# Two passes, main tokens first, over resident weights at the joints between layers

## The diff under test

At the three joints the kernel runs the main tokens' half ahead of the context's. Tiles 0 and 1 of the out projection stay as they were. Tiles 2 to 7 run their main columns first and their context columns afterwards, over the same weights, for which three more slots are laid into the attention's memory (`xhi`, `xlo`). The main tokens' sum and root come behind the first context tile; their residuals and squares run beside the other context tiles. The next layer's first three tiles run over the main columns as the norm delivers them, with the context's residual and its squares and sums between them; in layers 1 and 2 three more tiles follow with main columns alone, and the context columns of the six tiles come last, again over held weights. In layer 3 only three tiles are treated so, and they have no context columns. GpSimd adds no residuals any more, and the parked tensors are written in two parts. The diff, cut to its core:

```diff
+    XH, XL = (sb([P, NS, SLOT], F32R, x, sE) for x in ("xhi", "xlo"))
...
+    WSLOT = [(WH[:, i, :], WL[:, i, :]) for i in range(NS)] + [(XH[:, i, :], XL[:, i, :]) for i in range(NS)]
...
+    def give(m):
+        i = slot_of[m][0]
+        if i < NS or m < wt["six"]:
+            slots.append((i, [(pe, ("w", m))]))
...
+    class Two:
+        def __init__(self, n, wide, nk, rhs, sx, sc, stay=True):
+            self.n, self.stay = n, stay
+            self.main_tiles = [Tile(nk, rhs, sx, XSEG, 0) for _ in range(n)]
+            self.ctx_tiles = [Tile(nk, rhs, sc, CSEG, 0) for _ in range(n)]
+            self.steps = [(i, k) for k in range(nk) for i in range(wide)] + [(i, k) for i in range(wide, n) for k in range(nk)]
+        def main(self, i, k):
+            g = self.main_tiles[i]
...
+            block(g, k)
+            stage("product", g, k)
+        def context(self, i, k):
+            g = self.ctx_tiles[i]
...
+            m, c = g.blocks[k] = self.main_tiles[i].blocks[k]
...
+            stage("product", g, k)
+            if c == SLOT - P:
+                give(m)
...
+    def cross(before, l, first, leave, n):
...
+        for k in range(2):
+            stage("fetch_x", q, k, 0, T, att_end)
+            play(tile_stages(KD, H, src, SEGS, lambda g, k=k: out_evac(q, k, g, att_end, ja, sums), warm=() if k else [(None, 9)]))
+        last = Two(6, 0, KD, H, src, src)
+        for i, k in last.steps:
+            last.main(i, k)
+            if k == KD - 1:
+                stage("fetch_x", q, 2 + i, 0, T, att_end)
+                pump()
+                out_evac(q, 2 + i, last.main_tiles[i], att_end, ja, sums)
...
+        rest(0)
+        bx = root(NC_, T)
+        stage("rstd", [root_of(NC_, T, bx)])
+        banks.drop(*bx)
+        for i in range(1, 6):
+            rest(i)
...
+        for k in range(KD):
+            for i in {0: (0, 1), 1: (2,), 3: (3,), 5: (4,), 7: (5,)}.get(k, ()):
+                taken.append(out_take(q, 2 + i, last.ctx_tiles[i], att_end, ja))
+            sum_new(k, NC_, T, bx, new(k, NC_, T))
+            if k not in (3, 5):
+                out_square(*taken.popleft(), sums)
+            stage("zeros", idle, 2 if k < KD - 1 else 5)
+            if k in (2, 4):
+                lows.append(wt["made"])
+                prepare(False)
+        bc = root(0, NC_)
...
+        stage("zeros", idle, 8)
...
+        stage("rstd", [((10 + l, NC_), NC_, T, D, XSEG, bx, Rn, (pe, ("sq", (10 + l, NC_), KD - 1))), root_of(0, NC_, bc)])
...
+        for m in lows:
+            stage("weights_lo", m)
...
+        for k in range(KD):
+            t = tmps.take()
+            norm(NC_, T, k, t)
+            square = new(k, 0, NC_)
+            norm_2(NC_, T, k, t)
+            for i in range(3):
+                first.main(i, k)
+            sum_new(k, 0, NC_, bc, square)
...
+        stage("rstd", [((10 + l, 0), 0, NC_, D, CSEG, bc, Rn, (pe, ("sq", (10 + l, 0), KD - 1)))])
...
+        for k in range(KD):
+            t = tmps.take()
+            norm(0, NC_, k, t)
...
+    def two_in(before, l, evac):
+        sx, sc, tH = normed(l)
+        first = Two(6, 3, KD, H, sx, sc)
+        cross(before, l, first, evac, 6)
+        for i, k in first.steps[3 * KD:]:
+            first.main(i, k)
...
+        for n, (i, k) in enumerate(first.steps):
+            first.context(i, k)
...
+    def enter_3(gr, cq):
+        first = Two(3, 3, KD, H, *normed(3)[:2], False)
+        cross(before, 3, first, cq, 0)
...
-        def out_add(l, k, a, b, segs, R, final):
-            if k in (1, 3, 5):
-                w.wait_ge(*s_x[k].of(("xb", l)))
-                w.wait_ge(*dve.of(("xs", l, k)))
-                e.tensor_tensor(F[:, k, a:b], F[:, k, a:b], XB[:, k, a:b], ALU.add).then_inc(*pool.up(("xn", l, k)))
```

More of the change, by code:

```diff
@@ L263, in build_program @@
     s_x, s_tmp, s_ptmp = dmas("x", KD), dmas("tmp", NT), dmas("ptmp", NT)
-    s_ctx, s_park, s_cs2, s_out, s_fw = (dmas(x)[0] for x in ("ctx", "park", "cs2", "out", "fw"))
+    s_ctx, s_cs2, s_out, s_fw = (dmas(x)[0] for x in ("ctx", "cs2", "out", "fw"))
+    s_park = dict(zip((0, NC_), dmas("park", 2)))
     s_up, s_u = dmas("upark", NT), dmas("u", 6)
@@ L282, in build_program @@
     tiles += range(248, wall.shape[0])
-    wt = {"made": 0, "at": 0, "end": {}, "cap": len(tiles) - 1}
+    wt = {"made": 0, "at": 0, "end": {}, "cap": len(tiles) - 1, "limit": len(tiles) - 1, "gone": 0, "six": 0}
     plain, slot_free, last_h = set(), {}, []
+    slots, slot_of, held = deque((i, None) for i in range(NS)), {}, set()
     def block(tile, k, width=1):
         m = wt["at"] // 8
-        while wt["made"] <= min(m + AHEAD, wt["cap"]):
-            prepare()
+        let_go(m)
+        ahead(min(m + AHEAD, wt["cap"]))
+        assert wt["made"] > m
         tile.blocks[k] = (m, (wt["at"] % 8) * P)
@@ L293, in block, with let_go, ahead, prepare @@
         wt["at"] += width
-    def prepare():
-        stage("weights", wt["made"])
+    def let_go(m):
+        while wt["gone"] < m:
+            if wt["gone"] in slot_of and wt["gone"] not in held:
+                give(wt["gone"])
+            wt["gone"] += 1
+    def give(m):
+        i = slot_of[m][0]
+        if i < NS or m < wt["six"]:
+            slots.append((i, [(pe, ("w", m))]))
+    def ahead(top):
+        while wt["made"] <= top and (wt["made"] in plain or any(x[0] < NS or wt["made"] < wt["six"] for x in slots)):
+            prepare()
+    def prepare(lows=True):
+        m = wt["made"]
+        if m not in plain:
+            s = next(x for x in slots if x[0] < NS or m < wt["six"])
+            slots.remove(s)
+            slot_of[m] = s
+        stage("weights", m)
+        if lows:
+            stage("weights_lo", m)
         wt["made"] += 1
@@ L389, in wide_stages @@
         return [lambda k=k: step(k) for k in range(nk)]
+    class Two:
[6 more added lines that the diff above has]
+            g = self.main_tiles[i]
+            if self.stay and (i, k) == self.steps[0]:
+                let_go(wt["at"] // 8)
+                m = wt["at"] // 8
+                held.update(range(m, m + self.n))
+                wt["cap"] = min(m + self.n - 1, wt["limit"])
+            if k == 0:
+                g.banks = [banks.take()]
+            block(g, k)
+            stage("product", g, k)
+        def context(self, i, k):
+            g = self.ctx_tiles[i]
+            if k == 0:
+                g.banks = [banks.take()]
+            m, c = g.blocks[k] = self.main_tiles[i].blocks[k]
+            wt["cap"] = wt["limit"]
+            wt["end"][m] = (g, k)
+            stage("product", g, k)
+            if c == SLOT - P:
+                give(m)
     def play(stages):
@@ L435, in build_program @@
         stage("shift", k)
-        stage("square", 0, F, [(s_x[k], "x")], k, KD, 0, T, cs0, bk0, t)
+        stage("square", 0, F, [(s_x[k], "x")], k, 0, T, t)
+        stage("sum_squares", 0, k, KD, cs0, bk0, t)
         tmps.drop(t)
@@ L805, in layer_in, with out_take @@
         for k in range(KD):
-            stage("park", l, k, tx[k])
+            for a, b in SEGS:
+                stage("park", l, k, a, b, tx[k])
         R = rms_stages(10 + l, F, tx, 0, T, D, KD)
+        h_done[l] = dict.fromkeys((0, NC_), (dve, ("H", 10 + l, KD - 1)))
         return norm_stages(10 + l, tx, SEGS, (COEF[:, c + 8:c + 16], COEF[:, c:c + 8]),
                            (MODC[:, c0:c0 + 8], MODX[:, c0:c0 + 8]), (dve, ("coef_in", l)), 0, R, (act, ("rstd", 10 + l)), hfree)
-    def layer_out(l, tO, att_end, segs, final=False):
+    def out_take(l, k, g, att_end, ja):
+        a, b = g.groups[0][0], g.groups[-1][1]
+        j = tmps.take() if k else ja
+        stage("out_take", l, k, a, b, g, j, att_end)
+        banks.drop(*g.banks)
+        return l, k, a, b, ja, j
@@ L813, in layer_out, with out_square, out_evac, out_begin @@
+    def out_square(l, k, a, b, ja, j, sums):
+        if k:
+            stage("out_square", l, k, a, b, ja, j, [sums[x] for x in (0, NC_) if a <= x < b and x in sums])
+            tmps.drop(j)
+        for x in (0, NC_):
+            if a <= x < b:
+                sums[x] = (dve if k else act, ("osq", l, k, a))
+    def out_evac(l, k, g, att_end, ja, sums):
+        out_square(*out_take(l, k, g, att_end, ja), sums)
+    def out_begin(l, tO, att_end, segs):
         need(f"ga{l}")
         stage("coef_out", l)
-        a, b = segs[0][0], segs[-1][1]
@@ L816, in layer_out @@
         align()
         for k in range(KD):
[L818 to L831, removed]
@@ L832, in layer_out @@
-        for k in range(KD):
[L833 to L838, removed]
+            stage("o_split", l, k, segs[0][0], T, tO[k], att_end)
+        return [(dve, ("o", l, k)) for k in range(KD)]
+    def layer_out(l, tO, att_end):
+        src = out_begin(l, tO, att_end, XSEG)
+        ja, sums = tmps.take(), {}
+        for k in range(KD):
+            stage("fetch_x", l, k, NC_, T, att_end)
```

(186 more changed lines are left out.)

138 lines of the change are left out of this document (64 added, 74 removed).

## What the kernel has to compute

```python
def second_block(x, c, ctx, c_ctx, ...):
    for layer in range(DEPTH_2):                       # 4
        with_ctx_out = layer < DEPTH_2 - 1
        ...
        hx = rmsnorm(x, g_pre[layer]) * (1.0 + scale_x) + shift_x
        hc = rmsnorm(ctx, g_pre[layer]) * (1.0 + scale_c) + shift_c
        if kind == 0:
            yx, yc = mla_mixer(hx, hc, ...)
        elif kind == 1:
            yx, yc = swa_mixer(hx, hc, ...)
        else:
            yx, yc = hyena_mixer(hx, hc, ...)          # each ends with (o * silu(gate)) @ w_out
        x = x + gate_x * rmsnorm(yx, g_post[layer])
        if with_ctx_out:
            ctx = ctx + gate_c * rmsnorm(yc, g_post[layer])
    return x
```

## Baseline

| what | value |
|---|---|
| median of three runs | 3353.84 us |
| profiled execution, its span | 3353.8 us, 3351.9 us |
| TensorE busy (matmul) | 3056.9 us, 91% |
| VectorE, ScalarE, GpSimd busy | 1836.7, 1170.1, 95.5 us |
| mean granted clock of TensorE | 0.964 |
| weight load of TensorE, mean duration | 190 ns |
| first joint, 1574 to 1613: TensorE, VectorE, ScalarE busy | 26.99, 22.54, 19.45 us |
| first joint, end of the last square's sum, end of the second root | 1606.2, 1609.5 |
| last layer's end: last out add, root done, last residual done | 3329.8, 3333.7, 3345.7 |

### Profiler output for the unedited kernel

How to read it: one execution, slowest core, us unless ns; L and a number is a source line. 1 busy time by engine, 2 the same in 40 slices (tenths; PEclk the granted TensorE clock), 3 DMA queues, 4 the chain that set the end, 5 groups by cost and what they waited for, 6 DMA issues and landing times. The chain is left out here.

```text
span 3351.9 us, 36277 instructions
## 1 busy us (share of the span) xinstructions
PE 3056.9 (91%) x14632; PEld 2406.3 (72%) x14632; DVE 1836.7 (55%) x3194; ACT 1170.1 (35%) x2025; POOL 95.5 (3%) x150
## 2 busy tenths in 40 slices
PE   7999989999999998989998988989998888889997
PEld 6767658778886787767786766878865556667775
DVE  5446578787775564443545455365436666345443
ACT  3243332332224334443344444343221111344443
POOL 0000000100000000000000000020000000100000
PEclk9999989999999999999999999999999998999998
DMA  5322225545453320002210000323331212212002
GB/s 221 107 81 83 69 91 204 201 154 175 161 182 122 107 82 13 19 8 94 82 45 20 13 7 1 101 100 105 110 91 40 59 49 68 90 57 63 26 1 82
DMA packets 101055, 283.52 MB, mean 85 GB/s; under 512 B 16150, under 2 KB 33847, under 8 KB 100632
## 3 DMA queue, kind: packets, MB, share of 16 engines
q1 hardware_dynamic: 91448, 243.80, 22.2%
q0 software_dynamic: 7568, 32.48, 2.6%
q10 hardware_dynamic: 1872, 4.93, 0.4%
HBM read 257.05 MB, written 24.12 MB: 84 GB/s over the span
## 5 line engine op out<-in xcount | busy, mean ns | idle before, releaser
L1395 PE MATMUL ps<-hh,whi 128*128 128x512 f32 (+1 forms) x2688 | 1002.8, 373 | 24.4 <-DVE hl L2121 10.7
L1397 PE MATMUL ps<-hh,wlo 128*128 128x512 f32 (+1 forms) x2688 | 962.9, 358 | 0.0
L1396 PE MATMUL ps<-hl,whi 128*128 128x512 f32 (+1 forms) x2688 | 962.1, 358 | 0.0
L1395 PEld LDWEIGHTS ps<-hh,whi 128*128 128x128 f32 x2688 | 510.0, 190 | 131.5 <-issue 21.9
L1396 PEld LDWEIGHTS ps<-hl,whi 128*128 128x128 f32 x2688 | 511.5, 190 | 95.7 <-issue 19.5
L1397 PEld LDWEIGHTS ps<-hh,wlo 128*128 128x128 f32 x2688 | 508.8, 189 | 75.7
L2129 DVE TENSOR_TENSOR wlo<-raw,whi 128x1024 fp32r<-128x1024 f32 x267 | 325.9, 1223 | 259.2 <-ACT whi L1746 258.6
L1746 ACT ACTIVATE whi<-raw 128x1024 fp32r<-128x1024 f32 x267 | 281.1, 1055 | 319.0 <-PE ps L1397 295.4
L1611 PE MATMUL ps<-pt,v 128*128 128x256 f32 x768 | 223.4, 414 | 16.4 <-ACT pt L1944 16.2
L1944 ACT ACTIVATE pt<-ps 128x512 f32<-128x512 f32 (+1 forms) x200 | 109.8, 579 | 330.3 <-PE ps L1598 330.2
L1611 PEld LDWEIGHTS ps<-pt,v 128*128 128x128 f32 x768 | 135.1, 197 | 59.9 <-ACT pt L1944 33.0
(11 more groups left out here) (350 smaller groups left out, 4279.4 us busy)
## 6 DMA issues: line engine op xcount, KB each, us to landing
raw<-in_wall SPq DMA_DIRECT2D x261, 512.0 KB, 3.8
mb<-in_wmod SPq DMA_DIRECT2D x128, 512.0 KB, 3.6
xpark<-F POOLq DMA_DIRECT2D x32, 384.0 KB, 4.5
xb<-xpark SPq DMA_DIRECT2D x24, 384.0 KB, 4.2
upark<-tmp POOLq DMA_DIRECT2D x24, 384.0 KB, 2.8
u<-upark SPq DMA_DIRECT2D x24, 256.0 KB, 3.0
early<-in_wm SPq DMA_DIRECT2D x8, 512.0 KB, 5.3
early<-in_wmod POOLq DMA_DIRECT2D x8, 512.0 KB, 7.0
```

What stands on the lines that cost most here:

```text
L1395: e.matmul(out, L[0], R[0], start=start, stop=False)
L1396: e.matmul(out, L[0], R[1], start=False, stop=False)
L1397: return e.matmul(out, L[1], R[0], start=False, stop=stop)
```

## Expected

TensorE was taken to bound the kernel almost everywhere except at the second block's three joints, where it waits for a chain. Saving 22 us per joint, three times 66, less 6, gave 3294 us, range 3279 to 3316.

## Timing with the edit

The edit hardly moved the run time (-0.22%).

The changed kernel takes 3346.83 us (median of 20 runs, 3333.46 to 3352.48) against 3354.23 us for the kernel before (20 runs, 3344.88 to 3361.72). The ratio is 0.9978 with a 95% interval of 0.9968 to 0.9988: faster by about 7 us. The forecast was 3294 us, range 3279 to 3316.

The account below looks back on a forecast made before the run.

Parts of the forecast that it names:

- six context tiles of the out projection fit into the open stretch: At the joints, 48 blocks of 256 context columns at 0.35 us fill 16.6 us while the main chain runs.
- The way to a slower time: 256-column products pace at 0.19 us weight loads, not 0.115; some 720 cost 54 us more, giving 3362 us; slower 0.03.
- the next layer starts 28.5 us after the last main product: At a joint, context tile, sum, root, residuals with context adds, last square and sum, root, first split product total 28.5 us.
- root and first split product: End of the joint's chain: 3.0 us for the root and 2.5 to the first split product.
- a joint costs 16.5 us besides its products: Per joint, 12 us left open plus 4.2 for context square sums: about 16.5 instead of 39 us, 22 saved.
- 6 us taken off for everything else: Deduction from the 66 us saved, for third-joint context norms, dips of the clock and late weights.
- Late weights: Weights arriving late, one of three reasons for the 6 us taken off, without a size of its own.
- the context's square sums: Eight sums at about 0.52 us between the next layer's products add 4.2 us per joint.
- The dips of the clock: Clock dips, one of three reasons for the 6 us taken off, without a size of their own.
- The third joint: With three tiles and no second pass it can't hide its context norms; part of the 6 us taken off.
- Faster: Direction of the whole kernel's time: faster at a chance of 0.94, same 0.03, slower 0.03.
- The last layer's tail: End of the last layer, now without GpSimd, stays at about 12 us.

Follow-up runs that it names:

- four small edits: Context products between square sums, extra slots open to the last layer, network one tile later, sixth slot ahead of the context's norm, against the changed kernel: 3307.04 us together.

## Looking back

### Why the prediction was wrong

The main cause of the measured outcome: the change filled the joints, but in the order in which it queues the work TensorE, ScalarE, VectorE and one load wait for each other in four places. With four small edits to the order the three joints' stretches take 699.2 us instead of 738.6, 39.4 less, and the kernel 3307.0 us instead of 3346.8, at the same busy times of VectorE and ScalarE. Up to about 12 of the 39.4 us are the clock, which stood at its lower level for 24.3 us less of TensorE's products in these stretches once the waits were gone.

- **That six context tiles of the out projection fit into the open stretch** held. They were set at 16.6 us and took 17.3: 2.7 for the first tile and 14.5 for the 120 products of the other five, 0.121 us each. The way to a slower time, that products of 256 columns alone come no faster than 0.19 us (the duration that the profile gives one weight load), did not come about. The Trainium skill, "TensorE: Matmul & The Clock Gate", section "LDWEIGHTS (loading the stationary operand)", gives a weight load's time as its columns over 1.2, which makes 107 ns for 128 columns as an estimate; the measured pace of 0.121 us, a load and its product, is a little above it, and the 0.19 us of a record is longer than the pace.
- **That the next layer starts 28.5 us after the last main product** failed: it took 35.0. The chain was summed as if only ScalarE's and VectorE's own durations counted. ScalarE's second square waited 8.56 us for a temporary that TensorE's first square sum still had to read, and that sum stood behind all the context products. With three of the context tiles moved between the sums, in place of ten products with zeros at each joint, the distance was 31.9 us. The last 3.4 us are for the most part a term that the sum left out: the main tokens' eight square sums (about 0.9 us each) must run on TensorE too, and in that run TensorE is full until the last of them, with four products with zeros (0.9 us together) among them. About 0.9 us more lies behind that sum, where root and first split product took 6.4 us and 5.5 were set. The Trainium skill, "TensorE: Matmul & The Clock Gate", says in the sections "Architectural detail: the array is 16× 32×32, not 1× 128×128" and "Step-by-step: what each phase is for" that ScalarE and VectorE take their instructions strictly in order and that TensorE keeps its matmuls in order. The trace agrees: ScalarE ran nothing in its 8.56 us, though a finished context tile stood behind the waiting square.
- **That a joint costs 16.5 us besides its products, with 6 us taken off for everything else,** failed too, by more at the second and third joint. "Late weights" were named but not sized. The sixth tile's slot was queued behind the context's norm and cost TensorE 3.65 and 4.88 us of waiting; with it prepared ahead of that norm the two stretches were 5.4 and 6.7 us shorter. The next layer's first three tiles took 24.1 us at the first joint for 16.8 us of main products (24 blocks at 0.70), 7.3 more where 4.2 were set for the context's square sums. There TensorE follows the norm: ScalarE's parts of it begin 2.2 us apart, and 4.2 us apart the three times that a weight slot is split between them. None of the four edits shortens this; with all of them it was 24.1 us again. The dips of the clock were named without a size of their own: in the joints the lower level lasted 54.6 us against 37.5 before, outside them 217.9 against 201.6, and with these 16.3 us more of it the other stretches took 6.6 us longer.
- **The third joint** was expected to lose a few us on its context norm. It lost more on its weights: the extra slots are closed to the last layer, ScalarE waited 3.40 us for a slot with the next norm part behind it, and the first four tiles took 45.9 us (27.9 before). With the extra slots open they took 36.5 us, and the joint 8.0 us less. One wait of 4.67 us for the context's norm stays; that was of the expected kind.
- **The second joint's far end** was not in the prediction. The filter network's weights share memory with the extra slots, so their load moved from long before the network to behind the last context product, and on GpSimd's queue behind two stores that wait for VectorE; TensorE stood idle for 6.72 us, 4.6 of them before the load was issued and 2.1 until it landed. The joint with its projection and network took 324.6 us against 323.0 before: all of its gain was gone. With the network one tile later it took 315.8 us. Which of the two, the memory or the queue, would have to go first was not tried.
- **Direction and what remains.** Faster was right, the size was wrong: 11.5 us in the joints' stretches instead of 60, and 7.4 in the median, an eighth. With all four waits removed the joints are 50.9 us shorter than before. The 9 us still missing lie in two known terms, 3.4 us up to the next layer and 3.1 us in its first three tiles at each joint. Together these are more than 9; the lower clock level, which lasted 23.9 us in the three stretches against 37.5 before, gave some back, and how much is open. The last layer's tail stayed at 12 us, as expected.

### What to carry to other kernels

When independent work is put into a stretch in which TensorE waits, write down for each queue what stands behind the new work: a short product that another engine's buffer depends on (here a 0.9 us sum) costs the length of everything queued ahead of it. Ask of every borrowed buffer who loads into it next, when it comes free, and what stands ahead of that load on its own queue. Weight slots for what follows should be queued ahead of a long chain on the same engines, not behind it.

### What the runs showed of the hardware that was not expected

The part of the program ahead of the first joint, with the same instructions in all seven traces, took from 1501.3 to 1514.6 us, with 58.0 us of it at the clock's lower level in the shortest and 78.5 us in the longest. All stretches outside the joints together took from 2600.2 to 2613.3 us. In the 20 runs of the changed kernel the time goes from 3333.5 us at a mean granted clock of 0.962 to 3352.5 us at 0.958. So an edit of 3 us a joint is read from its own stretch, where the three joints agree to 0.03 us, and not from the whole time.

A short wait of TensorE may also cost more than its length. With the wait of 3.65 us at the first joint gone, its stretch was 5.4 us shorter; the time at the lower clock level in it was 6.8 us in the trace of the change and nothing in this one. Where the dip lies decides what it costs. Behind the wait the level was low from 1634.1 for 3.4 us: the 48 main products around it took 16.6 us, and 11.2 us without wait and dip, 5.4 apart, which is the 3.65 of the wait and 1.7 more, half of the dip. The other 3.4 us, from 1596.5, lay in the first three tiles, where TensorE waits for the norm anyway: they took 24.1 us with this dip and without it. That is one pair of executions, and the clock wasn't changed by itself.
